# Weight tiles moved ahead of w_ada tiles, sums among the convolution taps, and a third buffer for turned probabilities

**Trace summary.** How to read it: one execution, slowest core, us unless ns; L and a number is a source line. 1 busy time by engine, 2 the same in 40 slices (tenths; PEclk the granted TensorE clock), 3 DMA queues, 4 the chain that set the end, 5 groups by cost and what they waited for, 6 DMA issues and landing times.

```text
span 628.2 us, 6013 instructions; the slowest of 8 cores (619.4 to 628.2 us)
## 1 busy us (share of the span) xinstructions
PE 469.3 (75%) x1892; PEld 234.5 (37%) x1892; DVE 372.1 (59%) x997; ACT 168.7 (27%) x402; POOL 124.4 (20%) x139
## 2 busy tenths in 40 slices
PE   2468899997998667677696687687766777577765
PEld 0037655554555642243252343234322222222322
DVE  0059899987864966555655555555555654444434
ACT  1168542235514121311311311221131121111113
POOL 2000000000000333232232232332323232222200
PEclk9997999999999898898897998888979788988888
DMA  8993988397999699999999999999999999999991
GB/s 226 347 312 118 299 275 251 117 318 278 310 323 336 216 297 345 331 343 343 337 334 343 336 328 347 336 340 332 335 346 340 339 341 340 330 340 340 345 339 71
DMA packets 30289, 191.94 MB, mean 306 GB/s; under 512 B 3313, under 2 KB 3569, under 8 KB 9649
## 3 DMA queue, kind: packets, MB, share of 16 engines
q0 software_dynamic: 18432, 134.23, 62.9%
q1 hardware_dynamic: 11826, 57.34, 28.2%
HBM read 191.03 MB, written 0.52 MB: 305 GB/s over the span
## 4 chain that ended last, share of the span: by engine, by line
DMA 54%; PE 18%; DVE 18%; issue 4%; ACT 3%; SPq 2%; POOL 0%; DVEq 0%; ACTq 0%
DMA ada_reg<-in_peer_uv,idx 44%; PE ps L843 10%; DMA wide_reg<-in_w_in_t 5%; DVE conv_reg L1205 5%; DMA wide_reg<-in_peer_uv,idx 4%; DVE macc L1191 2%; PE ps L758 2%; DMA ada_reg<-in_w_ada 2%; DVE wide_reg L1132 2%; DVE wide_reg L1512 1%; DVE wide_reg L1154 1%; PE ps L818 1%; PE ps L610 1%; SPq L497 1%; PE ps L743 1%
## 5 line engine op out<-in xcount | busy, mean ns | idle before, releaser
L1512 DVE CUSTOM_DVE_ANT_0 wide_reg<-wide_reg,ps 128x1024 f32<-128x1024 f32 x63 | 77.0, 1222 | 86.5 <-DMA wide_reg<-in_peer_uv,idx 86.5
L1108 POOL DMA_INDIRECT ada_reg<-in_peer_uv,idx x52 | 48.9, 940 | 310.6 <-DVE idx L1452 207.2
L1512 DVE CUSTOM_DVE_ANT_0 wide_reg<-ada_reg,ps 128x1024 f32<-128x1024 f32 x52 | 63.5, 1221 | 67.6 <-DMA ada_reg<-in_peer_uv,idx 67.4
L1057 ACT ACTIVATE conv_reg<-conv_reg 128x2 f32<-128x2 f32 (+1 forms) x65 | 13.3, 205 | 292.9 <-DVE conv_reg L1512 292.9
L843 PE MATMUL ps<-ada_reg,conv_reg 128*128 128x512 f32 x112 | 60.2, 687 | 32.3 <-ACT conv_reg L1051 30.9
L843 PE MATMUL ps<-wide_reg,conv_reg 128*128 128x512 f32 x120 | 68.4, 719 | 20.2 <-ACT conv_reg L1051 20.2
L1108 POOL DMA_INDIRECT wide_reg<-in_peer_uv,idx x63 | 59.0, 937 | 113.7 <-PE ps L843 112.3
L843 PE MATMUL ps<-wide_reg 128*128 128x512 f32 x132 | 69.7, 677 | 14.7 <-ACT wide_reg L1051 14.7
L610 PE MATMUL ps<-wide_reg 128*128 128x158 bf16 (+2 forms) x480 | 56.7, 281 | 7.1 <-DVE wide_reg L1154 4.2
L843 PE MATMUL ps<-ada_reg,wide_reg 128*128 128x512 f32 x96 | 44.2, 603 | 15.9 <-ACT wide_reg L1051 15.9
L843 PEld LDWEIGHTS ps<-wide_reg 128*128 128x128 f32 x132 | 28.5, 222 | 56.6 <-issue 34.7
(11 more groups left out here) (206 smaller groups left out, 554.9 us busy)
## 6 DMA issues: line engine op xcount, KB each, us to landing
ada_reg<-in_w_ada SPq DMA_DIRECT2D x20, 1024.0 KB, 9.2
wide_reg<-in_w_in_t SPq DMA_DIRECT2D x20, 512.0 KB, 6.7
wide_reg<-in_w_out SPq DMA_DIRECT2D x4, 1024.0 KB, 14.1
qkv_reg<-in_wq_t SPq DMA_DIRECT2D x4, 1024.0 KB, 22.0
slab_reg<-in_xs SPq DMA_DIRECT2D x6, 512.0 KB, 23.1
qkv_reg<-in_w_ada SPq DMA_DIRECT2D x3, 1024.0 KB, 22.4
slab_reg<-in_wq_t SPq DMA_DIRECT2D x3, 1024.0 KB, 13.2
slab_reg<-in_bias SPq DMA_DIRECT2D x5, 288.0 KB, 8.1
```

The costliest lines, as they stand in the source:

```text
L1057: nc.scalar.activation(gelu[:, cols], dots[:, cols], ACT.Gelu_apprx_tanh).then_inc(gelu_done, 1)
L1108: pool.indirect_dma_start(uv_buf[n % PAIR_BUFS], None, io["peer_uv"], bass.IndirectOffsetOnAxis(ap=idx[:, n:n + 1], axis=0)).then_inc(uv_i ...
L1512: nc.vector.tensor_tensor_reduce(prod, uv_buf[n % PAIR_BUFS][:, 0:D], banks(Y_BANKS), 1.0, 0.0, ALU.mult, ALU.add, dots[:, n:n + 1]).then_ ...
```

**Starting point.**

| | us |
|---|---|
| median of 3 runs | 630.2 (629.26 to 632.01) |
| profiled execution | 630.0 |
| its span, slowest core (5) | 628.2 |
| spans of the 8 cores | 619.4 to 628.2 |

**Reference program.**

```python
sh1, sc1, gt1, sh2, sc2, gt2 = split(silu(c) @ w_ada + b_ada, 6)   # w_ada 1024 x 6144
h = rms_norm(x, g_pre_mix) * (1 + sc1) + sh1
p = h @ w_in                                   # 1024 x 2560: conv value and gate, q, k, v
conv = silu(layer_norm(depthwise_conv_31(a * sigmoid(gate))))
na = neighbourhood_attention(q, k, v, k_ctx, v_ctx, rpb)           # 8 heads of 64
x = x + gt1 * rms_norm(concat(conv, na) @ w_out, g_post_mix)
h = rms_norm(x, g_pre_ffn) * (1 + sc2) + sh2
# PEER: 8 heads, each picks 16 of 16384 experts for each token
idx, g = top_k_product_keys(h @ peer_wq, peer_keys)
f = sum_k g_k * gelu(h . u[idx_k]) * v[idx_k]
x = x + gt2 * rms_norm(f, g_post_ffn)
```

**Patch.** The loads of weight tiles 8 and 9 go ahead of the first w_ada tile, and every later pair one place ahead too. The sums 0, 1 and 2 are made after taps 18, 21 and 24, sum 3 after the channel sum, 4 and 5 before the deviation, 6 after the normalisation, 7 after the first two biased scores, 8 to 11 in and after the attention, and 12 and 13 after the gate rows; TensorE takes two tiles (14, 15) in place of three. The mean of the convolution is made a value and a query piece later, and its square is taken one piece later. The output weights are issued at most two ahead of the one that landed, `g_post1` after them, and `g_post2` moves into the region of the wide buffers. `probT` has three buffers, and the first probabilities are turned before the last value piece.

```diff
-        g_post2 = sb("g_post2_row", D)
+        g_post2 = wide.take(D)          # behind g_post1
-        probT = qkv.take(2, TT * P)
+        probT = qkv.take(PROBS, TT * P)  # PROBS = 3
-        MODS_BEFORE_CENTRED = 2
-        EARLY = KD + 1
-        ROW_SUMS = NADA - 3
+        MOD_AT_TAP = {18: 0, 21: 1, 24: 2}
+        EARLY = KD
+        ROW_SUMS = NADA - 2
...
+            for i in range(6, 8):
+                load_tile(i)
             for m in range(ADAS):
-                for i in range(6 + 2 * m, 8 + 2 * m):
+                for i in range(8 + 2 * m, 10 + 2 * m):
                     load_tile(i)
                 load_mod(m)
...
             sp.wait_ge(piece_mm, len(pieces))
-            sp.dma_start(g_post1, io["g_rows"][0]).then_inc(grow_in, 16)
             for k in range(0, KD, 2):
+                if k >= 4:
+                    sp.wait_ge(wout_in[k // 2 - 2], 16)
                 sp.dma_start(w_out[:, k:k + 2], ...)
...
+            sp.wait_ge(wout_in[KD // 2 - 2], 16)
+            sp.dma_start(g_post1, io["g_rows"][0]).then_inc(grow_in, 16)
             load_query_weights(0)
+            sp.dma_start(g_post2, io["g_rows"][1]).then_inc(grow_in, 16)
             for m in range(EARLY + ADAS, NADA):
                 load_mod(m)
-                if m == NADA - 2:
+                if m == EARLY + ADAS:
                     load_query_weights(1)
...
-                if t == 1:
+                if t == 2:
                     pe.wait_ge(conv_summed, 1)
                     mean_of(0, mean_mm)
...
             scores(1)
+            turn_probs(0)
             project_v(CA + 2)
-            turn_probs(0)
             turn_probs(1)
...
-                if n == number[("q", 2, OWN0)]:
+                if n == number[("v", 3, 0)]:
                     square_conv()
...
             conv_deviation()
+            swish_conv()
             read_piece(spread)
-            swish_conv()
...
+                if n == 7:
+                    pool.wait_ge(gate_read, 4)
...
                 if tap in LO_AT_TAP:
                     split_weights(LO_AT_TAP[tap])
+                if tap in MOD_AT_TAP:
+                    add_mod(MOD_AT_TAP[tap])
...
             channel_sum(conv)
-            for m in range(MODS_BEFORE_CENTRED):
-                add_mod(m)
-            split_weights(len(tiles) - 1)
+            add_mod(3)
             v.wait_ge(mean_mm, 1)
             nc.vector.tensor_tensor(conv, conv, mean, ALU.subtract).then_inc(centred, 1)
-            for m in range(MODS_BEFORE_CENTRED, EARLY):
-                if m == 4:
-                    v.wait_ge(sq_done, 1)
-                    channel_sum(conv_sq)
-                add_mod(m)
+            split_weights(len(tiles) - 1)
+            add_mod(4)
+            v.wait_ge(sq_done, 1)
+            channel_sum(conv_sq)
+            add_mod(5)
             v.wait_ge(cstd_done, 1)
...
+            add_mod(6)
...
             biased_scores(0)
             biased_scores(1)
+            add_mod(7)
             normalise(0)
```

More of the change, by code:

```diff
@@ L197, in build @@
         bias = [bias_a[:, h] if h < BIAS_A else bias_b[:, h - BIAS_A] for h in range(HEADS)]
-        qkv = region("qkv_reg", CA * KEYS + TT * D_NA + CA * OWN + 3 * KEYS + 2 * TT * P)
+        PROBS = 3
+        qkv = region("qkv_reg", CA * KEYS + TT * D_NA + CA * OWN + 3 * KEYS + PROBS * TT * P)
         k_sb = qkv.take(CA, KEYS)
@@ L524, in _ @@
             sp.dma_start(macc[0:1].rearrange("p a n -> p (a n)"), io["b_rows"]).then_inc(brow_in, 16)
+            for i in range(6, 8):
+                load_tile(i)
             for m in range(ADAS):
-                for i in range(6 + 2 * m, 8 + 2 * m):
+                for i in range(8 + 2 * m, 10 + 2 * m):
                     load_tile(i)
                 load_mod(m)
-            for i in range(14, 18):
+            for i in range(16, 18):
                 load_tile(i)
@@ L536, in _ @@
             sp.dma_start(x_own[:], io["xs"][OWN0:OWN0 + OWN, :]).then_inc(own_in, 16)
-            sp.dma_start(g_post2[:], io["g_rows"][1]).then_inc(own_in, 16)
             load_tile(19)
@@ L714, in turn_probs @@
                 if u == 0:
-                    pe.wait_ge(act_read, len(by_act))
+                    pe.wait_ge(act_read, len(by_act) - 1)
                 if u >= 1:
@@ L743, in outputs @@
                         last = nc.tensor.matmul(bank(O_BANK)[HD * j:HD * j + HD, cols], v_sb[rows, b, d0:d0 + HD],
-                                                probT[rows, j, b * P:(b + 1) * P], start=(b == 0), stop=(b == TT - 1))
+                                                probT[rows, u % PROBS, b * P:(b + 1) * P], start=(b == 0), stop=(b == TT - 1))
                 last.then_inc(out_mm, 2)
@@ L750, in mix @@
                     pe.wait_ge(swished, CC)
+                    pe.wait_ge(act_read, len(by_act))
                 if k == 0 and h == 1:
@@ L975, in copy_probs @@
                 act.wait_ge(prob_turned, u + 1)
-                if u >= 2:
-                    act.wait_ge(out_mm, u - 1)
-                nc.scalar.copy(probT[:, u % 2, 0:HALF], banks(PT_BANKS)[:, 0:HALF]).then_inc(pT_act, 1)
+                if u >= PROBS:
+                    act.wait_ge(out_mm, u - PROBS + 1)
+                nc.scalar.copy(probT[:, u % PROBS, 0:HALF], banks(PT_BANKS)[:, 0:HALF]).then_inc(pT_act, 1)
             def copy_out(g):
@@ L988, in _ @@
             read_piece(spread + 1)
-            read_piece(spread + 2)
             for g in range(1, PAIRS + 1):
@@ L993, in _ @@
                     probs(2 * g)
+                if g == 1:
+                    read_piece(spread + 2)
                 copy_probs(2 * g - 1)
@@ L1257, in copy_probs @@
                 v.wait_ge(prob_turned, u + 1)
-                if u >= 2:
-                    v.wait_ge(out_mm, u - 1)
+                if u >= PROBS:
+                    v.wait_ge(out_mm, u - PROBS + 1)
                 full = (TT - 1) * P
                 rows = last_rows(u)
-                nc.vector.tensor_copy(probT[:, u % 2, HALF:full], banks(PT_BANKS)[:, HALF:full])
-                nc.vector.tensor_copy(probT[rows, u % 2, full:full + P], banks(PT_BANKS)[rows, full:full + P]).then_inc(pT_dve, 1)
+                nc.vector.tensor_copy(probT[:, u % PROBS, HALF:full], banks(PT_BANKS)[:, HALF:full])
+                nc.vector.tensor_copy(probT[rows, u % PROBS, full:full + P], banks(PT_BANKS)[rows, full:full + P]).then_inc(pT_dve, 1)
             def gate_row(m):
@@ L1273, in gate_row @@
                 if m == 0:
-                    v.wait_ge(grow_in, 16)
-                    v.wait_ge(own_in, 32)
-                nc.vector.tensor_tensor(dst, src, (g_post1 if which == 0 else g_post2[:])[:, cols], ALU.mult).then_inc(gate_read, 1)
+                    v.wait_ge(grow_in, 32)
+                    v.wait_ge(own_in, 16)
+                nc.vector.tensor_tensor(dst, src, (g_post1 if which == 0 else g_post2)[:, cols], ALU.mult).then_inc(gate_read, 1)
             biased_scores(0)
             biased_scores(1)
+            add_mod(7)
             normalise(0)
```

**Forecast.** VectorE and TensorE were taken to bound the kernel up to the first scores, VectorE the later, and near-full DMA from the first gather; 2.3 + 1.2 + 1.5 = 5 us gave 625 us, range 619.5 to 630.5.

**Outcome.** The edit hardly moved the run time (-0.33%).

The changed kernel takes 627.95 us (median of 12, 626.08 to 629.29), the kernel before 629.45 us (median of 12); the ratio is 0.9967 with a 95% interval of 0.9952 to 0.9981. That is a gain of a third of a per cent (0.0033 x 629.5 = 2.1 us by the ratio), clear of zero, and less than half of the forecast 0.8%. One of the twelve runs of the kernel before, 647.19 us, was in a slower state of the chip and does not enter the ratio.

The account below looks back on a forecast made before the run.

Parts of the forecast that it names:

- More room ahead of the scores: Up to the first scores: TensorE gives back its 2.3 us wait for biased scores, plus 1.2 us from an earlier start.
- VectorE's wait for a w_ada tile: Ahead of the biased scores: 2.1 us goes, as sums 0 to 2 among the taps free the buffers sooner.
- The attention: In the attention: first turned probabilities ahead of the last value projection and a third buffer save perhaps 1.5 us of waits.
- The tail: After the gate rows: sums 12 and 13 follow; last w_ada tiles may come 1 to 3 us late, taking back part.
- its strongest way to the other side: At the second columns: a wait of some 6 us for w_ada delays queries and gathers, near 632 us; slower 0.10.
- VectorE's idle 5.6 us: Behind the gate rows: VectorE waits 5.6 us for the output projection; 4.7 us of sums fit if tiles are in.
- From the gathers on: First gather to the end: DMA is near full, so 5 us at the first gather is 5 us at the end.

Follow-up runs that it names:

- the attention half undone: Two buffers for turned probabilities and the first turn behind the last value piece, against the kernel with the second head's query weights behind tile 15: 625.57 us, 0.9920 of before.

**Why the prediction was wrong in its size.**

**The main cause.** In the mean of the cores the change gained 5.7 us up to the output projection and lost 3.6 of them right behind it, because the last w_ada tiles (1 MB each) did not come earlier with the work. The second columns of the modulation need the last of them, tile 15. Before, it landed at 186.8 us in the mean, 2.0 us ahead of the end of the output projection, and the columns did not wait for it. In the changed kernel it landed at 189.1 us, 6.0 us behind the end of the output projection. On the slowest core it was issued 3 us earlier than before (178.3 against 181.4 us) and landed 3.4 us later (193.0 against 189.6), as the queue ahead of it was longer: a late w_ada tile took a median of 14.3 us from issue to landing there, against 8.1. Moving one load, the query weights of the second head, behind tile 15 brought tile 15 in 3.2 us earlier and the columns 3.0, and made the kernel 3.8 us faster by the ratios (624.39 us, 0.9906 of before, against 0.9967), with the same bytes and the same sums. That shows the order in the queue as the main cause. With that one load moved the change gains 5.9 us on the kernel before, where 5 were forecast. The pacing of the output weights, two at a time, is a smaller part: without it tile 15 landed 1.3 us earlier.

**More room ahead of the scores (forecast 3.5 us).** The size was right, one of its reasons was not. The last matmul of the last value piece came 2.4 us earlier in the mean (151.6 to 149.1) with one turn of probabilities, 0.98 us, now ahead of it: 3.4 us like for like. The first biased scores moved by 6.1 us (145.0 to 138.9), more than TensorE could use. The forecast let VectorE's wait for a w_ada tile (0.7 to 2.6 us by core) vanish because sums among the taps free the buffers sooner. That wait did vanish, but with the three sums taken out of the taps again it stayed away, and the biased scores moved by only 0.6 us. Two sums fewer ahead of them are 4.7 us of the 6.1; the rest was not taken apart.

**The attention (forecast 1.5 us).** Right in kind, somewhat low. Of four waits of TensorE, 0.56, 0.79, 0.88 and 0.47 us, the first three are gone, 2.2 us, and the last is left. With two buffers for turned probabilities and the first turn put back behind the last value piece, the output projection ended 2.5 us later.

**The tail (forecast: perhaps 1 to 3 us late, "part of it" given back, and nothing taken off the sum).** This is the step that failed. The prediction saw the late tiles, and named them in its strongest way to the other side, but left them out of the sum: 5 us at the output projection was written down as 5 us at the first gather. The term was 3.6 us in the mean at the columns, and on the latest core 5.6 of 5.8 us. Its room was reckoned by VectorE's idle 5.6 us ahead of the gated output, and that was the wrong room: with all late sums taken off VectorE the gated output (the output projection times the gate row) came 2.2 us earlier, the columns did not, and the kernel took 627.93 us, the same 0.9967. The room that counted was the queue's, and there the prediction counted one tile of 1 MB more. In program order, from the output weights on, 8 MB stand ahead of tile 13, where it was 5.5 MB before: 4 MB of output weights, 1 MB of post-norm rows, 1 MB of query weights, tile 12 and another 1 MB of query weights. Ahead of tile 15, on which the columns wait, they are 10 MB in place of 8.5, as the second head's query weights stood ahead of it before too. At the 326 GB/s of that stretch 1 MB is 3.2 us of queue, which is what moving the one load gave.

**What the gather start loses beyond that.** Between the copied columns and the first gather another 1.0 us went in the mean (17.9 us before, 18.9 after). On the three cores where TensorE's clock was full again in time this stretch took 18.1 us, on the other five 18.8 to 20.0, so most of the loss goes with the clock, which fell while the tiles were awaited; the section on the hardware shows it. The 0.3 us that the three full-speed cores lose too (18.05 us, where seven of the eight cores took 17.75 before) are not explained.

**From the gathers on.** That an earlier first gather ends the kernel earlier held in the main: with the query weights moved, the first gather came 2.6 us earlier in the mean than in the changed kernel and the mean span was 3.0 us shorter. It did not hold to the microsecond. With the attention half undone the first gather came 1.2 us later and the mean span was 3.0 us longer, and in the changed kernel the latest first gather is 2.1 us later than before although the longest span is 2.2 us shorter. So part of the measured gain of 2.1 us may stem from this last stretch, and that was not tested.

**What to carry to other kernels.**

When work is moved earlier, ask of every load behind the moved point what stands ahead of it in its queue, and take its landing, not the idle time of the engine that uses it, as the room there is. Put what is needed first first: one load of 1 MB that is needed later, ahead of three that are waited for, cost 3.0 us at the columns, of 5.7 gained up to there, and 3.8 us of the kernel's time by the ratios. And when a list of waits shows two engines held by loads, take the later landing: freeing VectorE from its 4.2 us wait alone did not change the kernel's time.

**What the runs showed of the hardware.**

**TensorE's clock falls in the wait.** In the kernel before, TensorE was busy for all 6 us from 184 to 190 us and its granted clock stayed at 1.00 from 190 to 195. On core 1 of the changed kernel it was busy 1.75 of the 6 us, and the granted clock of 190 to 195 us is 0.69, a mix of the two levels, 2.4 and 1.2 GHz. Its columns came late, at 194.2 us, and its transposes ran at the full clock again. On core 7, with the same span of 626.0 us, TensorE had waited 4.3 us for sum 13, until 187.3 us; its clock fell within 184 to 190 us and was at the lower level, 1.2 GHz, throughout 190 to 195:

```profile
184.00:190.00 6.00, 2.70 (x16) 0.68 (x16) 4.74 (x7) 1.16 (x4) 0.00 (x0) 0.59 1.01 321
190.00:195.00 5.00, 2.88 (x16) 0.20 (x8) 1.26 (x3) 1.50 (x5) 0.00 (x0) 0.50 1.00 329
```

The slowest core of the kernel with the query weights moved had the lower level in that stretch, too:

```profile
184.00:190.00 6.00, 3.01 (x25) 0.48 (x18) 3.42 (x8) 2.88 (x10) 0.00 (x0) 0.99 1.00 347
190.00:195.00 5.00, 3.95 (x17) 3.18 (x18) 2.23 (x9) 1.51 (x4) 0.00 (x0) 0.50 0.95 334
```

What it costs is read from the transposes and the first queries. The chain of core 3 of the changed kernel, and of core 5 of the kernel before:

```profile
189.80 1.97 PE ps L804 x8
...
191.89 5.11 PE ps L825 x32
```

```profile
196.61 0.67 PE ps L797 x4
...
197.97 4.14 PE ps L818 x32
```

The queries take 5.11 in place of 4.14 us, and the piece with the transposes 1.97 in place of 0.67 us (it holds eight of them in place of four). The Trainium skill, in "TensorE: Matmul & The Clock Gate", section "Part 1: The HAM clock gate", says that TensorE's clock is halved when it has been idle and comes back when it is busy again; these rows agree: the granted clock fell where TensorE was busy 1.75, 2.70 and 3.01 of 6 us, and stayed at 1.00 where it was busy throughout. So a wait for a load ahead of TensorE's work can be paid twice: core 7 took 20.0 us from the copied columns to its first gather, core 1 18.1.

**Cores drift apart in the loads.** The cores of one run differ by 8 to 9 us in span (619.4 to 628.2 us before, 617.6 to 626.0 after). In the changed kernel the four output-weight loads, two at a time, were issued within 8.9 us on core 3 (147.8 to 156.7) and needed 11.5 to 11.8 on cores 1, 5 and 7 (151.4 to 163.2 on core 1), the three with the late columns (193.1 to 194.3 us); on the other five it was 8.9 to 10.2. Unpaced, the last was issued by 151.6 us on every core. The Trainium skill, in "HBM Reference", section "Specifications (TRN2)", says that the two cores of a domain share its bandwidth, about 358 GB/s each; the 329 to 335 GB/s that each core of both kernels moved from 215 to 616 us, with its DMA engines 0.97 to 0.99 busy, lie below it. Which core is late differs from run to run, and why was not tried.
